# A depthwise convolution on TensorE: rows copied by 32x32 identity blocks, layer-norm sums placed inside it

**Trace summary.** The page is one execution under the profiler, slowest core; times in us unless marked ns, Lnnn a source line. Parts: engine busy times, 40 slices in busy tenths (PEclk is TensorE's granted clock), DMA queues, the critical chain, the costliest instruction groups (busy, mean ns, idle before and its releaser), DMA issues.

```text
span 186.7 us, 4021 instructions; the slowest of 8 cores (185.1 to 186.7 us)
## 1 busy us (share of the span) xinstructions
PE 179.6 (96%) x1468; PEld 170.2 (91%) x1468; DVE 104.2 (56%) x323; ACT 105.6 (57%) x258; POOL 85.0 (46%) x107
## 2 busy tenths in 40 slices
PE   5699999999999999999999999999999999999993
PEld 4499999999888999999999999999999999999981
DVE  1528999997978262866565443333444433344441
ACT  3535988888868654475555545554444555544431
POOL 3000898979840000136565555555444444444450
PEclk9999999999999999999999999999999999999999
DMA  6899999999509999999999999999999999700002
GB/s 137 228 273 335 334 318 319 315 345 328 199 4 286 283 323 296 333 329 342 333 344 348 339 339 316 348 327 325 290 308 348 331 339 334 284 4 0 0 0 112
DMA packets 10242, 49.91 MB, mean 267 GB/s; under 512 B 1264, under 2 KB 1392, under 8 KB 6640
## 3 DMA queue, kind: packets, MB, share of 16 engines
q1 hardware_dynamic: 9936, 49.37, 81.5%
q10 hardware_dynamic: 288, 0.30, 0.5%
HBM read 49.14 MB, written 0.52 MB: 266 GB/s over the span
## 4 chain that ended last, share of the span: by engine, by line
PE 89%; DMA 4%; DVE 3%; SPq 1%; issue 1%; ACT 0%; DVEq 0%
PE ps L791 42%; PE ps L707 17%; PE ps L803 16%; PE ps L744 8%; DMA big<-in_gate 4%; DVE ps L539 2%; PE ps L648 2%; PE ps L685 2%; PE ps L657 1%; PE ps L673 1%; DVE vT L550 0%; DVE uT L477 0%; PE ps L716 0%; ACT out_sb L432 0%; PE ps L776 0%
## 5 line engine op out<-in xcount | busy, mean ns | idle before, releaser
L302 POOL TENSOR_TENSOR wd_lo<-small,wd_hi 128x1024 fp32r<-128x1024 f32 x22 | 52.0, 2365 | 74.0 <-ACT wd_hi L410 49.4
L791 PEld LDWEIGHTS ps<-hT,big 128*128 128x128 f32 x672 | 78.0, 191 | 1.5
L791 PE MATMUL ps<-hT,big 128*128 128x130 f32 x672 | 78.2, 275 | 0.0
L707 PE MATMUL ps<-hT,big 128*128 128x160 f32 x224 | 31.0, 299 | 0.0
L707 PEld LDWEIGHTS ps<-hT,big 128*128 128x128 f32 x224 | 30.5, 190 | 0.2 <-issue 0.2
L539 DVE SCALAR_TENSOR_TENSOR ps<-uT,cols,ps 128x130 f32<-128x130 f32 x91 | 25.2, 347 | 0.0
L353 ACT ACTIVATE prods<-uT,cols 128x130 f32<-128x130 f32 x77 | 24.2, 390 | 1.5 <-DVE uT L477 1.5
L410 ACT ACTIVATE wd_hi<-small 128x1024 fp32r<-128x1024 f32 x22 | 22.9, 1043 | 2.0 <-DMA small<-in_w_down 2.0
L281 POOL TENSOR_TENSOR pool_acc<-pool_acc,prods 128x130 f32<-128x130 f32 x53 | 21.9, 446 | 2.1 <-ACT prods L353 2.1
L624 DVE SCALAR_TENSOR_TENSOR y_g<-ps,cols,y_g 128x128 f32<-128x128 f32 x21 | 7.4, 351 | 27.1 <-ACT y_g L422 27.1
L422 ACT ACTIVATE y_v<-ps,cols 128x128 f32<-128x128 f32 x21 | 9.6, 455 | 21.7 <-PE ps L791 21.7
(11 more groups left out here) (106 smaller groups left out, 185.2 us busy)
## 6 DMA issues: line engine op xcount, KB each, us to landing
big<-in_w_up SPq DMA_DIRECT2D x22, 1024.0 KB, 23.0
small<-in_w_down SPq DMA_DIRECT2D x22, 512.0 KB, 23.1
big<-in_w_in SPq DMA_DIRECT2D x6, 1024.0 KB, 20.2
small<-in_w_out SPq DMA_DIRECT2D x8, 512.0 KB, 23.8
big<-in_w_in SPq DMA_DIRECT2D x2, 512.0 KB, 10.5
diag<-in_diag SPq DMA_DIRECT2D x2, 512.0 KB, 28.3
xT<-in_x SPq DMA_DIRECT2D x2, 320.0 KB, 5.0
big<-in_gate SPq DMA_DIRECT2D x2, 256.0 KB, 6.2
```

Of the source, the lines that this page charges most:

```text
L302: g.tensor_tensor(wd_lo[:, p % WD, :], small[:, p % SMALL, :], wd_hi[:, p % WD, :].bitcast(F32), ALU.subtract).then_inc(wd_lo_ready, 1)
L707: ins = mm(ps[:, bank + c % 2, 0:W], big[:, c % BIG, half, k, :], (hT if c else xg)[:, k, :], start=(k == 0), stop=(k == KT - 1))
L791: ins = mm(ps[:, (2 * p + half) % UP_BANKS, 0:TC], big[:, p % BIG, half, k, :], h2, start=(k == 0), stop=(k == KT - 1))
```

**Timings so far.**

- measured, median of 3 runs: 188.99 us (188.01 to 189.16)
- the profiled execution: its time: 188.85 us
- its span on the slowest core: 186.7 us (cores: 185.1 to 186.7)
- TensorE matmuls busy: 179.6 us, 96%
- VectorE, ScalarE, GpSimd busy: 104.2, 105.6 and 85.0 us
- granted TensorE clock, by core: 0.991 to 1.000
- chain that ended last: TensorE 89%, DMA 4%, VectorE 3%

**Computes.**

```python
def layernorm(x, g, b):
    mu = jnp.mean(xf, axis=-1, keepdims=True)
    var = jnp.mean(jnp.square(xf - mu), axis=-1, keepdims=True)
    return (xf - mu) * lax.rsqrt(var + EPS) * g + b

def conformer_conv_module(h, w_in, b_in, dw, dw_b, ln_g, ln_b, w_out, b_out):
    a, g = jnp.split(h @ w_in + b_in, 2, axis=-1)
    u = causal_dwconv(a * jax.nn.sigmoid(g), dw, dw_b)      # 31 taps, each channel by itself
    return jax.nn.silu(layernorm(u, ln_g, ln_b)) @ w_out + b_out

x = x + conformer_conv_module(rmsnorm(x, norm_mix), ...)    # D = 1024, all float32
x = x + conv_ffn(rmsnorm(x, norm_ffn), ...)                 # 2 x 2816 channels, 3 taps, gated
```

**Patch.**

- The 32 rows of each block are copied by a 32x32 part of the identity that reads those 32 rows alone, where a 128x32 part read all 128 rows. The sixteen matmuls are ordered so that successive ones have other rows and other columns, and each group of 32 rows has a PSUM bank of its own. ScalarE copies them out in two instructions.
- The sums of the statistics, six matmuls behind the convolution of tile 7, become nine: two ahead of it, two after six of its eight rounds, five behind it. VectorE's three additions that folded tiles 5 and 6 are gone.
- GpSimd folds the squares of tiles 0 to 3 before its share of tile 5, not after it.
- VectorE takes 21 first taps of tile 5, not 19, so ScalarE and GpSimd have two fewer. It adds tile 6 from PSUM before it joins tile 5. ScalarE squares tile 6 before tile 5.

The declarations of two semaphores that are no longer used are left out.

```diff
--- before.py
+++ after.py
@@ -50,7 +50,7 @@
     GROUPS = P // GROUP
     SPAN = TC + SHIFTS * (ROUNDS - 1)
     assert SPAN + SHIFTS - 1 == W + 1
-    FIRST_TAPS = (18, 18, 18, 18, 18, 19, TAPS, TAPS)
+    FIRST_TAPS = (18, 18, 18, 18, 18, 21, TAPS, TAPS)
     DVE_TILES = tuple(c for c in range(KT) if c not in PE_TILES)
 
     POOL_SUMS = [0]
@@ -58,9 +58,9 @@
         POOL_SUMS.append(POOL_SUMS[-1] + max(TAPS - taps - 1, 0))
 
     PRODUCTS_BEFORE = (0, 4, 15, 25, 35, 45, 56, 66)
-    SQUARES_AFTER = (64, 73)
-    SQUARED_LATE = (4, 5, 6, 7)
-    COPIES_AFTER = (69, 76)
+    SQUARES_AFTER = (64, 70)
+    SQUARED_LATE = (4, 6, 5, 7)
+    COPIES_AFTER = (67, 73)
 
     GLU_AT = {0: {16: 1}, 1: {9: 2}, 2: {8: 3}, 3: {3: 4, 14: 5}, 4: {8: 6}, 5: {8: 7}}
 
@@ -88,9 +88,11 @@
 
 
     B_GATE, B_A, B_STAT, B_PECONV = 0, 2, 7, (0, 2)
-    B_SPREAD = 6
+    B_SPREAD, COPY_ENDS = ((6, 7, 0, 2), (1, 2, 3, 6)), ((2, 4), (3, 4))
     B_IDLE = 5
     B_CONV = (4, 5)
+    FOLD_AHEAD = 5
+    MIDDLE = 6
     B_MEAN, B_VAR, B_RMS2 = 6, 7, 4
     B_OUT = (0, 1, 2, 3, 4, 5, 4, 5)
     B_DOWN = 6
@@ -122,7 +124,7 @@
         shifts = sb("shifts", [P, len(PE_TILES), GROUPS, SPAN])
         neg_shift = sb("neg_shift", [P, TC])
         off_sq = sb("off_sq", [P, TC])
-        off_sum = sb("off_sum", [P, 2, TC])
+        off_sum = sb("off_sum", [P, TC])
         var = sb("var", [P, TC])
         cols = sb("cols", [P, NCOLS])
         ones = sb("ones", [P, P])
@@ -269,6 +271,11 @@
 
             number = 0
             for c in range(KT):
+                if c == FOLD_AHEAD:
+                    pool.wait_ge(v_squared, 1)
+                    g.tensor_tensor(sq[:, 0:2, 0:TC], sq[:, 0:2, 0:TC], sq[:, 2:4, 0:TC], ALU.add).then_inc(squares_folded, 1)
+                    pool.wait_ge(squares_folded, 1)
+                    g.tensor_tensor(sq[:, 0, 0:TC], sq[:, 0, 0:TC], sq[:, 1, 0:TC], ALU.add).then_inc(squares_folded, 1)
                 count = TAPS - FIRST_TAPS[c]
                 for i in range(2, count + 1):
                     pool.wait_ge(product_ready, number + min(i + 1, count))
@@ -288,13 +295,9 @@
                     ins.then_inc(pool_tap, 1)
                 number += count
 
-            pool.wait_ge(v_squared, 1)
-            g.tensor_tensor(sq[:, 0:2, 0:TC], sq[:, 0:2, 0:TC], sq[:, 2:4, 0:TC], ALU.add).then_inc(squares_folded, 1)
-            pool.wait_ge(squares_folded, 1)
-            g.tensor_tensor(sq[:, 0, 0:TC], sq[:, 0, 0:TC], sq[:, 1, 0:TC], ALU.add).then_inc(squares_folded, 1)
             pool.wait_ge(shifted, 1)
             pool.wait_ge(*shifted_ready[4])
-            g.tensor_tensor(off_sum[:, 0, :], vT[:, 3, :], vT[:, 4, :], ALU.add).then_inc(off_folded, 1)
+            g.tensor_tensor(off_sum[:, :], vT[:, 3, :], vT[:, 4, :], ALU.add).then_inc(off_folded, 1)
 
             pool.wait_ge(h2_ready, KT)
             for p in range(NP):
@@ -364,8 +367,12 @@
 
             def copy_shifts(n):
                 a.wait_ge(spread_out, n + 1)
-                s.activation(shifts[:, n].rearrange("p (b g) t -> p b (g t)", b=2), ps[:, B_SPREAD:B_SPREAD + 2, 0:GROUPS // 2 * SPAN],
-                             ACT.Copy).then_inc(copied, 1)
+                ends = (0,) + COPY_ENDS[n]
+                for first, end in zip(ends[:-1], ends[1:]):
+                    banks = B_SPREAD[n][first:end]
+                    step = banks[1] - banks[0] if end - first > 1 else 1
+                    s.activation(shifts[:, n, first:end, :], ps[:, banks[0]:banks[-1] + 1:step, 0:SPAN],
+                                 ACT.Copy).then_inc(copied, 1)
 
             a.wait_ge(taps_loaded, 16)
             ends = PRODUCTS_BEFORE[1:] + (len(products),)
@@ -512,6 +519,12 @@
                 v.tensor_tensor(vT[:, c, :], vT[:, c, :], pool_sum[:, n % 2, :], ALU.add).then_inc(dve_conv, 1)
 
             dve.wait_ge(taps_loaded, 16)
+
+            def pe_out(n):
+                c = PE_TILES[n]
+                dve.wait_ge(pe_conv, n + 1)
+                v.scalar_tensor_tensor(out=vT[:, c, :], in0=ps[:, B_PECONV[n], 0:TC], scalar=col("dw_b", c),
+                                       in1=neg_shift[:, :], op0=ALU.add, op1=ALU.add).then_inc(pe_conv_out, 1)
 
             taps_done = [0, 0]
             for n, c in enumerate(DVE_TILES):
@@ -551,24 +564,10 @@
                                         ALU.add).then_inc(shifted, 1)
                     if j in GLU_AT.get(c, {}):
                         glu_up_to(GLU_AT[c][j])
+            pe_out(0)
             join(n, taps_done)
             join_pool(n)
             assert next_glu[0] == KT
-            def pe_out(n):
-                c = PE_TILES[n]
-                dve.wait_ge(pe_conv, n + 1)
-                v.scalar_tensor_tensor(out=vT[:, c, :], in0=ps[:, B_PECONV[n], 0:TC], scalar=col("dw_b", c),
-                                       in1=neg_shift[:, :], op0=ALU.add, op1=ALU.add).then_inc(pe_conv_out, 1)
-
-            pe_out(0)
-            dve.wait_ge(dve_conv, len(DVE_TILES))
-            dve.wait_ge(pe_conv_out, 1)
-            v.tensor_tensor(off_sum[:, 1, :], vT[:, 5, :], vT[:, 6, :], ALU.add).then_inc(late_off, 1)
-            for n, c in enumerate((5, 6)):
-                dve.wait_ge(v_squared, squared[c])
-                if n:
-                    dve.wait_ge(late_squares, n)
-                v.tensor_tensor(sq[:, 4, 0:TC], sq[:, 4, 0:TC], sq[:, c, 0:TC], ALU.add).then_inc(late_squares, 1)
             pe_out(1)
 
             def over_tiles(ap, width=TC):
@@ -664,13 +663,13 @@
                     pe.wait_ge(ident_ready, 1)
                     pe.wait_ge(edge_ready, len(PE_TILES))
                 else:
-                    pe.wait_ge(copied, n)
+                    pe.wait_ge(copied, 2 * n)
                 pe.wait_ge(glu_ready, c + 1)
-                for g in range(GROUPS):
-                    for s in range(SHIFTS):
-                        to = slice(s * GROUP, (s + 1) * GROUP)
-                        b, first = B_SPREAD + g // 2, g % 2 * SPAN
-                        ins = mm(ps[to, b, first:first + SPAN], ident[:, g * GROUP:(g + 1) * GROUP], uT[:, c, s:s + SPAN],
+                for d in range(SHIFTS):
+                    for g in range(GROUPS):
+                        s = (g + d) % SHIFTS
+                        rows, to = slice(g * GROUP, (g + 1) * GROUP), slice(s * GROUP, (s + 1) * GROUP)
+                        ins = mm(ps[to, B_SPREAD[n][g], 0:SPAN], ident[rows, rows], uT[rows, c, s:s + SPAN],
                                  start=True, stop=True, skip_group_check=True)
                 ins.then_inc(spread_out, 1)
 
@@ -678,7 +677,7 @@
                 bank = B_PECONV[n]
                 if rounds[0] == 0:
                     pe.wait_ge(diag_loaded[n], 16)
-                    pe.wait_ge(copied, n + 1)
+                    pe.wait_ge(copied, 2 * (n + 1))
                 for q in rounds:
                     for g in range(GROUPS):
                         to, m = slice(g * GROUP, (g + 1) * GROUP), (q * GROUPS + g) * GROUP
@@ -717,26 +716,41 @@
                                  stop=(k == SHIFT_TILES[-1]))
                     ins.then_inc(shift_summed, 1)
 
-            def stats():
-
+            def off(tile, **ends):
+                return mm(ps[:, B_MEAN, 0:TC], ones[:, :], tile, **ends)
+
+            def squares(c, **ends):
+                pe.wait_ge(v_squared, squared[c])
+                return mm(ps[:, B_VAR, 0:TC], ones[:, :], sq[:, c, 0:TC], **ends)
+
+            def first_stats():
+                pe.wait_ge(squares_folded, 2)
+                squares(0, start=True, stop=False)
+                squares(4, start=False, stop=False)
+
+            def middle_stats():
                 pe.wait_ge(off_folded, 1)
-                mm(ps[:, B_MEAN, 0:TC], ones[:, :], off_sum[:, 0, :], start=True, stop=False)
-                pe.wait_ge(late_off, 1)
-                mm(ps[:, B_MEAN, 0:TC], ones[:, :], off_sum[:, 1, :], start=False, stop=False)
-                pe.wait_ge(squares_folded, 2)
-                mm(ps[:, B_VAR, 0:TC], ones[:, :], sq[:, 0, 0:TC], start=True, stop=False)
-                pe.wait_ge(late_squares, 2)
-                mm(ps[:, B_VAR, 0:TC], ones[:, :], sq[:, 4, 0:TC], start=False, stop=False)
+                off(off_sum[:, :], start=True, stop=False)
+                pe.wait_ge(*shifted_ready[6])
+                off(vT[:, 6, :], start=False, stop=False)
+
+            def last_stats():
+                squares(6, start=False, stop=False)
+                pe.wait_ge(*shifted_ready[5])
+                off(vT[:, 5, :], start=False, stop=False)
+                squares(5, start=False, stop=False)
                 pe.wait_ge(*shifted_ready[KT - 1])
-                mm(ps[:, B_MEAN, 0:TC], ones[:, :], vT[:, KT - 1, :], start=False, stop=True).then_inc(off_ready, 1)
-                pe.wait_ge(v_squared, squared[KT - 1])
-                mm(ps[:, B_VAR, 0:TC], ones[:, :], sq[:, KT - 1, 0:TC], start=False, stop=True).then_inc(squares_ready, 1)
```

(13 more changed lines are left out.)

**Forecast.** The prediction took TensorE to bound the kernel; fillers would start at 54.88 us plus copies of 0.6 to 0.7, against 55.74, winning about 0.2 us: 188.7 us, range 187.9 to 189.4.

**Effect.** New time over old: 1.0095, so slower.

| | before | after |
|---|---|---|
| measured, median | 188.99 us (188.01 to 189.16) | 190.76 us (190.13 to 191.52) |
| ratio | | 1.0095, interval 1.0064 to 1.0126 |
| the profiled execution: time, span of the slowest core | 188.85, 186.7 us | 191.07, 187.5 us |
| common shift's sums to the first `w_out` matmul, median of 8 cores | 20.69 us | 21.54 us |
| of it: gating of tile 6 to gating of tile 7 | 6.44 us | 6.77 us |

The kernel became slower by 1.8 us, 0.95%. The last four rows are differences of times in the traces, the first three of them between pieces of the chain of waits. The loss of 0.85 us between the shift's sums and `w_out` stands on every core, within 0.1 us.

What follows compares the result with a forecast made beforehand.

Steps and rivals of the forecast that it cites:

- The copies of 32 rows at a time: Second convolution's 16 copy matmuls on TensorE: small blocks overlap more, taking 0.6 to 0.7 us instead of 1.28.
- The way to slower that the prediction named: Small copy blocks overlap no more, copies stay 1.28 us, three added statistics matmuls stay on the path: 189.4 us.
- Nine statistics matmuls at 0.22 us each: Around tile 7's convolution: four sums ahead of its end (0.88 us), five behind (1.10 us), replacing six.
- the prediction's sum: Fillers start at 50.03 + s + 0.89 + 0.88 + 1.98 + 1.10 = 54.88 + s, s being the second copies; 55.74 before.
- That place does not move: TensorE's one wait in the changed stretch, for the last gated tile after VectorE's tile 5 taps, stays at 50.03 us.
- VectorE's tail and GpSimd's timing for the sums: After the convolution, addition, square and matmul take some 1.1 us, no longer than five matmuls; GpSimd's folds come early enough.
- The gain then passes on to the end: Behind the fillers TensorE has no idle time, so the about 0.2 us won reaches the kernel's end.

**Why the prediction was wrong.**

The kernel became slower by 1.8 us (ratio 1.0095, 1.0064 to 1.0126), where 0.2 us were to be won; 190.76 us lies outside the range of 187.9 to 189.4. **The main cause lies in two places. In the stretch that the change touches, 0.85 us are lost on every core (20.69 to 21.54 us from the sums of the common shift to the first `w_out` matmul): 0.54 us because nine sums placed inside and behind the convolution take 2.58 us where six behind it took 1.52, which outweighs the faster copies, and 0.33 us because GpSimd's moved fold slows a VectorE tap from 0.34 to 0.75 us. The rest, about 1 us, comes from outside it. Where traces show it, it is lost at the end, on some cores only, where storing the output takes up to 2 us longer.** In the trace of the same change in a TensorE program 14 instructions shorter the first loss was kept and the second gone.

- **The copies of 32 rows at a time: right.** They were forecast at 0.6 to 0.7 us for 1.28 and took 0.56; the convolution right behind them took 0.13 us longer (1.02 for 0.89). The way to slower that the prediction named, copies as long as before, did not happen.
- **"Nine statistics matmuls at 0.22 us each": wrong, and the largest miss in the stretch.** A full-width sum costs 0.22 us behind another sum, but 0.42 us behind the 32-column matmuls of the convolution. The kernel before pays that once, the change three times, since it cuts the convolution twice. With copies of 0.56 us the prediction's sum gives 5.41 us from copies to fillers (54.88 + 0.56 less the start at 50.03), and 6.24 were measured: the nine sums took 2.58 us and not 1.98, and the convolution 3.07 and not 2.87. Against the kernel before, sums went from 1.52 us (0.42 and five of 0.22) to 2.58 us (0.64, 0.64, 0.42 and four of 0.22), and with the copies' 0.72 us won that makes 1.06 + 0.20 - 0.72 = 0.54 us lost, as measured (5.71 to 6.24 us). The rows that the prediction had before it showed more than six times 0.22: from the end of the convolution at 54.19 us to the fillers at 55.74 they leave 1.55 us for six sums. With all nine sums behind the convolution the same middle pair took 0.45 us instead of 0.64, and copies to fillers 5.81 us on four cores, 6.05 to 6.16 on the others. The Trainium skill, page "TensorEngine Tiling (Array Packing)", section Key Properties, says that changing the tiling mode drains TensorE; the traces fit this, with 0.2 us more for the first full-width sum here.
- **"That place does not move": wrong by 0.33 us.** The last gated tile comes later by that much, behind a VectorE tap that took 0.75 instead of 0.34 us. The tap reads two operands from SBUF, and GpSimd's fold of the squares, 0.74 us long, had been moved beside it. The prediction looked at whether GpSimd's folds came early enough, not at what they ran beside. With the fold moved to the middle of tile 5 the tap took 0.35 us again and the tile came 0.18 us earlier; the remainder went to a VectorE addition with two SBUF operands that now started 0.11 us into a GpSimd addition (0.50 us, for 0.28 in the change and 0.36 before). The Trainium skill, page "SBUF — State Buffer", section Who interferes with whom, says that such a VectorE instruction contends with a GpSimd one that reads SBUF; the traces agree with these numbers, and the taps with one operand in PSUM kept 0.33 to 0.37 us beside GpSimd. When the two start counts too: the 0.28 us were taken just ahead of a GpSimd addition.
- **VectorE's tail and GpSimd's timing for the sums: right.** The last addition (0.35 us) and square (0.31 us) waited for nothing but the convolution and the addition.
- **"The gain then passes on to the end": incomplete.** From `w_out` to the last matmul nothing changed (124.8 us in both). But TensorE's program grew by 13 instructions (3014 to 3027 in the traces), and a 16 KB transfer of instructions that the kernel before does not make in the last 20 us of its span now comes at 180 to 190 us on nearly every core, on nine of sixteen only after the end of its span. In two traces, of the change and of its variant with the fold in the middle of tile 5, the five cores where the transfer began during the store took 4.3 to 4.7 us from the last store's issue to the end, and the other eleven 2.5 to 3.2 us. As the time is that of the slowest of eight cores, a few such cores suffice: with the unaltered change on a second chip the mean span of the cores rose by 1.1 us and that of the slowest by 2.0 us. In the shorter program the transfer was out of the store, and all eight ends took 2.5 to 2.8 us; with 24 small matmuls more at the start of the change it came ahead of the store, and no end took more than 3.4 us. The Trainium skill, page "Runtime: NRT & Kernel Launch", section Instruction fetch mechanics, says that the sequencer fetches instructions in 16 KiB blocks and calls the cost of a boundary mostly hidden; the traces agree on the size, and here, inside the final store, the cost wasn't hidden.
- **What stays open.** A smaller lengthening, ends of 3.0 to 3.4 us, came on one die or on pairs of neighbouring cores with no transfer inside the store, the profiled execution of the change among them. No run isolates it. In that execution 1.4 us of the 2.2 us of longer time lie outside the spans, so its trace can't show them. Why the transfer starts 1.7 us ahead of the last store's issue on one core, 0.3 to 0.5 us behind it on another and after the end on others is not known either. The comparison with the shorter program (ratio 1.0042, 1.0021 to 1.0063) was made on a chip with a lower clock than the others, and there the slowest span rose in the mean by 0.35 us only, so the split of 0.85 and 1 us rests on the traces and not on that ratio. One test at full clock, with the program lengthened by small matmuls at its start, spoilt its own start.

**What to carry to other kernels.**

Price an inserted matmul by what it stands behind: here a full-width one behind 32-column ones cost 0.42 us instead of 0.22, so work that is "filled in" between blocks of another shape is best put where the shape changes anyway. Before moving a GpSimd instruction, look at what VectorE runs there, and keep it away from VectorE instructions with two operands in SBUF (0.75 us for 0.34 here). And when a small edit costs more than its own stretch lost, compare the ends core by core: a program that was 13 instructions longer put an instruction transfer into the last store of some cores.

**What the runs showed that was not expected.**

Sixteen 32x32 copies ran in 0.56 us, 2.3 times faster than sixteen 128x32 ones in 1.28 us. Uninterrupted 32-column matmuls took from 1.98 to 2.32 us for 64 instructions, on different cores of the same execution. And small matmuls put where TensorE seemed to wait were not free: 24 of 64 columns took 2.8 to 5.2 us.
